# Ascending query tiles in two attention mixers, and expert items whose 32-token tails alternate with the full products

**Profile.** One profiled execution on the slowest core, in us unless ns is written; L12 is line 12 of the kernel. 1 busy time (PEld: TensorE's weight loads), 2 busy tenths in 40 slices (PEclk: granted clock), 3 DMA queues, 4 the chain that ended last, 5 costly groups with the idle time before them and its releaser, 6 DMA issues.

```text
span 2815.0 us, 38108 instructions
## 1 busy us (share of the span) xinstructions
PE 2636.8 (94%) x15278; PEld 2064.3 (73%) x15278; DVE 1359.4 (48%) x1989; ACT 1043.6 (37%) x1414; POOL 82.4 (3%) x72
## 2 busy tenths in 40 slices
PE   7999999998899999899989999988997899999994
PEld 6888888745678888586668888867765777777772
DVE  3434443633344243537634323345653666666666
ACT  3222231532232122325523212243542455555552
POOL 1000010000100000000000000000000000000000
PEclk9999999956899999999999999999999899999997
DMA  3222232100123222131112313212113577777773
GB/s 140 97 108 80 105 106 103 61 0 1 48 87 116 82 101 105 57 119 33 44 60 90 124 70 108 99 58 105 46 46 122 188 258 259 261 263 258 259 259 139
DMA packets 50174, 328.28 MB, mean 117 GB/s; under 512 B 5792, under 2 KB 5920, under 8 KB 18080
## 3 DMA queue, kind: packets, MB, share of 16 engines
q1 hardware_dynamic: 44608, 310.59, 30.6%
q0 software_dynamic: 4032, 13.88, 1.4%
q10 hardware_dynamic: 1440, 2.50, 0.3%
HBM read 317.51 MB, written 9.44 MB: 116 GB/s over the span
## 4 chain that ended last, share of the span: by engine, by line
PE 88%; DVE 5%; ACT 3%; issue 2%; DMA 1%; POOL 1%; ACTq 0%; DVEq 0%; SPq 0%; POOLq 0%
PE ps L2114 16%; PE ps L2116 16%; PE ps L2115 16%; PE ps L778 5%; PE ps L1378 4%; PE ps L1369 3%; PE ps L1379 3%; PE ps L1380 3%; PE ps L1419 2%; PE ps L1405 2%; PE ps L333 2%; PE ps L1420 1%; PE ps L1421 1%; PE ps L355 1%; PE ps L868 1%
## 5 line engine op out<-in xcount | busy, mean ns | idle before, releaser
L2114 PE MATMUL ps<-xh,wh 128*128 128x512 f32 x1472 | 584.4, 397 | 36.3 <-DVE xl L1971 13.3
L2115 PE MATMUL ps<-xl,wh 128*128 128x512 f32 x1472 | 579.7, 394 | 0.0
L2116 PE MATMUL ps<-xh,wl 128*128 128x512 f32 x1472 | 579.1, 393 | 0.0
L1737 ACT CAST wh<-raw 128x2048 fp32r<-128x2048 f32 (+3 forms) x133 | 269.4, 2025 | 361.9 <-PE ps L2116 347.3
L1742 DVE TENSOR_TENSOR wl<-raw,wh 128x2048 fp32r<-128x2048 f32 (+3 forms) x133 | 325.4, 2447 | 150.3 <-ACT wh L1737 150.3
L1594 DVE TENSOR_TENSOR wml<-raw_m,wmh 128x2048 fp32r<-128x2048 f32 (+1 forms) x146 | 307.5, 2115 | 124.6 <-ACT wmh L1454 124.6
L2114 PEld LDWEIGHTS ps<-xh,wh 128*128 128x128 f32 x1472 | 281.1, 191 | 101.5 <-issue 22.2
L2115 PEld LDWEIGHTS ps<-xl,wh 128*128 128x128 f32 x1472 | 281.2, 191 | 59.9 <-issue 1.5
L2116 PEld LDWEIGHTS ps<-xh,wl 128*128 128x128 f32 x1472 | 280.5, 191 | 59.6
L1454 ACT CAST wmh<-raw_m 128x2048 fp32r<-128x2048 f32 (+1 forms) x146 | 257.3, 1768 | 64.0 <-PE ps L1380 41.1
L2114 PE MATMUL ps<-ah,wh 128*128 128x512 f32 x528 | 205.4, 389 | 0.0
(11 more groups left out here) (330 smaller groups left out, 3762.6 us busy)
## 6 DMA issues: line engine op xcount, KB each, us to landing
raw_m<-in_moe SPq DMA_DIRECT2D x104, 1024.0 KB, 5.8
raw<-in_ffn_up SPq DMA_DIRECT2D x65, 1024.0 KB, 4.8
raw<-in_in SPq DMA_DIRECT2D x30, 1024.0 KB, 4.8
raw_m<-in_moe SPq DMA_DIRECT2D x32, 768.0 KB, 4.2
raw<-in_ffn_down SPq DMA_DIRECT2D x12, 1536.0 KB, 6.4
raw<-in_ffn_down SPq DMA_DIRECT2D x12, 1280.0 KB, 5.4
raw<-in_out SPq DMA_DIRECT2D x12, 1024.0 KB, 4.8
raw<-in_cmp SPq DMA_DIRECT2D x8, 1024.0 KB, 4.8
```

The lines of the kernel that those rows point to most:

```text
L1737: nc.scalar.copy(wh[:, slot, 0:size], raw[:, slot, 0:size]).then_inc(hi_ready, 1)
L2114: nc.tensor.matmul(dst, hi_w, hi_x, start=(k == 0), stop=False)
L2115: nc.tensor.matmul(dst, hi_w, lo_x, start=False, stop=False)
L2116: return nc.tensor.matmul(dst, lo_w, hi_x, start=False, stop=(k == last_k))
```

**Timings so far.**

| | before |
|---|---|
| time, median of 3 runs | 2814.12 us (2798.58 to 2820.8) |
| profiled execution | 2816.78 us, span 2815.0 us |
| TensorE matmul busy | 2636.8 us (94%) |
| VectorE, ScalarE busy | 1359.4 us (48%), 1043.6 us (37%) |
| chain that ended last | TensorE 88%, VectorE 5%, ScalarE 3%, issue 2%, DMA 1% |
| mean granted TensorE clock | 0.949 |

**Computes.**

```python
def hybrid_mixer(h, ...):                       # called twice
    ...
    o_cmp, p_cmp = cmp_attention(q, kc_c, vc_c)          # 31 compressed keys
    idx = select_blocks(p_cmp, s_len)                    # 16 of 8 blocks: all
    o_sel = sel_attention(q, kv(ks), kv(vs), idx)        # causal over 512 keys
    o_win = win_attention(q, kv(kw), kv(vw))             # window 512: causal too
    o_attn = g[0] * o_cmp + g[1] * o_sel + g[2] * o_win
    o_conv = short_conv(u, bg, cg, conv_w)
    return jnp.concatenate([o_attn, o_conv], axis=-1) @ w_o

def moe_swiglu(h, w_router, wg, wu, wd):        # 8 experts, 2 for each token
    ...
    for e in range(N_EXPERTS):
        out = out + gate[..., e:e + 1] * swiglu(h, wg[e], wu[e], wd[e])
```

**Modification.**

`TILES` is ascending, in both mixers of the second block: the 128-key tile comes first and the 512-key tile last. In the experts an even item now has its split products first and its tail behind them, and an odd item its tail first, so that two tails follow one another. The transposes of hidden rows, the index product and the engines' work on them move by one item.

```diff
@@ -56,7 +56,7 @@
 EXTRA = (2 * S - NE) // CAP
 PLAN = 16
 NPAD = NCMP + 1
-TILES = (3, 2, 1, 0)
+TILES = (0, 1, 2, 3)
 STEPS = 8 * NT
 DENSE = 10
 WIN = 4 * NCMP
@@ -1358,16 +1358,22 @@
 
                     grp, half = n // 2, n % 2
                     w, j = up_size(grp), grp // 2
-                    if n == 0:
-                        pe.wait_ge(e_xtail, p + 1)
-                    pe.wait_ge(e_hi, p * NI + (n + 1))
-                    if half == 0 and grp >= 2:
-                        pe.wait_ge(e_glu, p * 6 + (grp - 1))
-                    for k in range(4):
-                        both = raw_m[:, n % RAWS, 2 * w * k:2 * w * (k + 1)].rearrange("p (b c) -> p b c", b=2)
-                        for g in range(ways(j)):
-                            nc.tensor.matmul(ps[32 * g:32 * g + 32, 2 + grp % 2, 0:P], xg_tail[:, 4 * half + k],
-                                             both[:, :, HD * g:HD * (g + 1)], start=(half == 0 and k == 0), stop=(half == 1 and k == 3))
+                    def tail():
+                        if n == 0:
+                            pe.wait_ge(e_xtail, p + 1)
+                        pe.wait_ge(e_hi, p * NI + (n + 1))
+                        if half == 0 and grp >= 2:
+                            pe.wait_ge(e_glu, p * 6 + (grp - 1))
+                        for k in range(4):
+                            both = raw_m[:, n % RAWS, 2 * w * k:2 * w * (k + 1)].rearrange("p (b c) -> p b c", b=2)
+                            for g in range(ways(j)):
+                                mm = nc.tensor.matmul(ps[32 * g:32 * g + 32, 2 + grp % 2, 0:P], xg_tail[:, 4 * half + k],
+                                                      both[:, :, HD * g:HD * (g + 1)], start=(half == 0 and k == 0),
+                                                      stop=(half == 1 and k == 3))
+                        return mm
+
+                    if half:
+                        tail()
                     if n == 0:
                         pe.wait_ge(e_xlo, p * 2 + 2)
                     pe.wait_ge(e_lo, p * NI + (n + 1))
@@ -1378,6 +1384,8 @@
                         nc.tensor.matmul(dst, xg_hi[:, kk], wmh[:, n % SPLITS, cols], start=(kk == 0), stop=False)
                         nc.tensor.matmul(dst, xg_hi[:, kk], wml[:, n % SPLITS, cols], start=False, stop=False)
                         mm = nc.tensor.matmul(dst, xg_lo[:, kk], wmh[:, n % SPLITS, cols], start=False, stop=(kk == KD - 1))
+                    if not half:
+                        mm = tail()
                     mm.then_inc(e_done, 1)
 
                 def turn_hidden(j):
@@ -1407,7 +1415,7 @@
                                                       raw_m[:, n % RAWS, at:at + 256], start=(c == 0), stop=(c == FE - 1))
                         return mm
 
-                    if n > UPS:
+                    if n % 2:
                         tail()
                     pe.wait_ge(e_glo, p * 3 + (first_c // 4 + 2))
                     pe.wait_ge(e_lo, p * NI + (n + 1))
@@ -1419,19 +1427,19 @@
                             nc.tensor.matmul(dst, gg_hi[:, c], wmh[:, n % SPLITS, cols], start=(c == 0), stop=False)
                             nc.tensor.matmul(dst, gg_hi[:, c], wml[:, n % SPLITS, cols], start=False, stop=False)
                             mm = nc.tensor.matmul(dst, gg_lo[:, c], wmh[:, n % SPLITS, cols], start=False, stop=(c == FE - 1))
-                    if n == UPS:
+                    if n % 2 == 0:
                         mm = tail()
                     mm.then_inc(e_done, 1)
 
                 for n in range(UPS):
                     up(n)
-                    if n in (4, 8):
+                    if n in (5, 9):
                         turn_hidden(n // 4 - 1)
-                    if n == 6:
+                    if n == 7:
                         index(p + 1)
                 for n in range(UPS, NI):
                     down(n)
-                    if n == UPS:
+                    if n == UPS + 1:
                         turn_hidden(2)
                     if n == UPS + 1:
                         turn_x(p + 1, 0)
@@ -1483,8 +1491,8 @@
                 for n in range(NI):
                     if n % 2 == 0 and 2 <= n <= UPS:
                         silu(n // 2 - 1)
-                    if n in (5, 9, 13):
-                        hidden((n - 5) // 4)
+                    if n in (6, 10, 14):
+                        hidden((n - 6) // 4)
                     if n == 14:
                         x_hi_part(p + 1, 0)
                     if n == 16:
@@ -1655,7 +1663,7 @@
                         row = dve.value_load(plan[0:1, 0, bass.ds(p + 1, 1)], min_val=0, max_val=BLOCKS * NE - 1)
                         expert = dve.value_load(plan[0:1, 1, bass.ds(p + 1, 1)], min_val=0, max_val=NE - 1)
                         choose(p + 1, bass.ds(row, 1), bass.ds(expert, 1))
-                    if n == 7:
+                    if n == 8:
                         dve.wait_ge(e_gather, p * 32 + 32)
                         dve.wait_ge(e_sidx, p + 1)
                         indices(p + 1)
```

**Predicted.** The prediction took TensorE to bound the kernel in experts and mixers, busy 94% of the span. From 2814 us it took 21 for the experts and 6 for the mixers, giving 2787 us, range 2768 to 2806.

**Outcome.** The kernel now needs 0.6% less time.

The changed kernel takes 2796.61 us (median of 11 runs, 2772.26 to 2806.88); the kernel before took 2815.68 us in the 11 runs beside it. The ratio is 0.994, with a 95% interval of 0.9913 to 0.9967. The profiled execution took 2797.15 us, its span is 2795.3 us.

What follows compares the result with a forecast made beforehand.

Steps and rivals of the forecast that it cites:

- The price of a border: Experts, TensorE: entering and leaving a tail of 16 instructions costs about 0.34 us, saved 72 times, 24 us.
- The total for the experts: Experts: 24 us from 72 saved pairs of borders, taken as 21 because items 12 and 13 had less to save.
- I expect no new wait: Experts: splits and loads have slack of some us, so pairing the tails should bring no new wait.
- The term of the mixers: Both mixers: ascending tiles win 3 us in each, 6 in all, of some 10 us at most in each.
- what nothing hides: End of each mixer: the last exp, transposes and copies, unhidden, are four times as long with ascending tiles.
- The slow clock that the forecast wanted back: Last 8 steps of a mixer: TensorE's granted clock falls to 0.50; about 5 us at most to win in each.
- the way to a slower kernel: Mixers: clock stays low through the 512-key tile, some 20 us lost each, about 2833 us; slower by over 1%: 0.04.

Runs made afterwards that it cites:

- the changed kernel's second profile: The changed kernel run again, unedited, against the kernel before: 2799.68 us, ratio 0.9928; its profiled run took 2803.38 us.

**Why the prediction was right in its direction and size, and where it was wrong.**

The main cause of the outcome is the pairing of the tails: TensorE works through the same matmuls of the experts in 18.3 us less, because the small 128x32 products come in half as many groups. With this change alone, and the one wait it brought taken away, the experts took 555.0 us instead of 574.9 and the kernel 2796.69 us instead of 2818.18. The prediction was 2787 us with a range of 2768 to 2806; measured were 2796.61 us, 19 us less than before where 27 were forecast.

The price of a border was right. The forecast put entering and leaving a tail, the group of small products of an item, at 0.34 us. In the changed kernel a group of two tails has the same entry (0.32 us after the last product, against 0.23 between products) and the same exit (0.33 us) as a single one had, and takes 1.89 us instead of twice 1.01: 0.33 us are saved in a pair. The Trainium skill, page "TensorEngine Tiling (Array Packing)", section "Key Properties", says that changing the tiling mode drains TensorE; the trace agrees on the entry, 0.32 us into the 128x32 groups against 0.24 us into transposes, which keep the full array.

The total for the experts was near. 21 us were forecast, 18.3 us came in the profile and 19.9 us without the new wait. The length of a pass shows it directly. GpSimd's timeline, kernel before, then with the experts alone changed; a pass goes from one store of rows to the next:

```profile
2348.59 0.98 POOL L1292 DMA_INDIRECT expert_rows<-y_rows,sidx  x1 [40.34 <-DVE y_rows L1663]
...
2420.02 0.99 POOL L1292 DMA_INDIRECT expert_rows<-y_rows,sidx  x1 [40.35 <-DVE y_rows L1663]
```

```profile
2416.23 0.99 POOL L1292 DMA_INDIRECT expert_rows<-y_rows,sidx  x1 [34.88 <-DVE y_rows L1671]
...
2485.03 0.99 POOL L1292 DMA_INDIRECT expert_rows<-y_rows,sidx  x1 [34.88 <-DVE y_rows L1671]
...
2557.22 0.99 POOL L1292 DMA_INDIRECT expert_rows<-y_rows,sidx  x1 [34.88 <-DVE y_rows L1671]
```

A pass is 71.43 us before and 68.80 us after (to the second of the three stores): 2.6 us for 9 pairs, or 0.29 each instead of 0.33. Transposes and the index product explain a part: they now stand directly ahead of a split product, and there an exit of about 0.1 us is paid once more, in five places of a pass. Two items without them, from the start of a tail to that of the tail two items on, took 7.91 us before; from one group of two tails to the next they take 7.55 with the experts alone changed, so 0.36 us are saved. With the first transposes of a pass between them it was 8.46 and is 8.14, so 0.32. The pair at the passage from the up items to the down items had less to save, as only transposes stood between its tails before.

The step that said "I expect no new wait" failed. The pass that begins at 2485.03 us takes 72.19 us: in it VectorE stood 6.27 us at a small copy that waits for the stored rows of the expert before, the split of the next weights came late, and TensorE stood 3.16 us. In the kernel before VectorE stood there at most 2.9 us and TensorE never did. The forecast spoke of splits and loads having some microseconds of slack, but not of what VectorE, which makes the splits, waits for ahead of them in its own order. With the experts alone changed this cost TensorE 5.9 us in the profile; in two profiles of the changed kernel 0.9 and 4.0 us. With the copy five items later no such wait was left. Why the store is slower in some passes (in the pass named, the copy began 11.3 us after the store was issued; in one of the kernel before, 8.1 us) isn't shown.

The term of the mixers was mis-sized: 6 us forecast, 3.6 us measured (ratio 0.9989, 0.998 to 0.9999) with the order of the tiles alone; in two profiles of the changed kernel the mixers were 2.0 and 0.3 us shorter together. The mechanism was named, the size of what is given back was not counted. In the second mixer the first 24 of 32 attention steps, which carry the convolution's products, became 15.3 us shorter (119.0 to 103.7), as TensorE, busy in 96 of 100 us there, has shorter tiles; the last 8 steps and the end became 13.3 us longer (24.7 to 38.0). In those steps nothing fills TensorE's waits. Timeline of them in the changed kernel:

```profile
2079.77 0.69 DVE L1140 CUSTOM_DVE_ANT_0 sc<-ps,mask 128x512 f32<-128x512 f32 x1
...
2080.38 0.69 DVE L1140 CUSTOM_DVE_ANT_0 sc<-ps,mask 128x512 f32<-128x512 f32 x1
...
2081.13 0.80 PE L833 MATMUL ps<-kh,qh 64*128 64x512 f32 x2 [1.75 <-DVE st L1140]
...
2090.20 1.11 PE L848 MATMUL ps<-consts,sc 128*128 128x128 f32 x8 [1.53 <-ACT pt L954]
...
2094.99 1.95 PE L868 MATMUL ps<-pt,vgate 128*64 128x256 f32 x16 [0.78 <-ACT pt L954]
```

A masked maximum of a 128-key tile in the same mixer before:

```profile
2076.03 0.28 DVE L1140 CUSTOM_DVE_ANT_0 sc<-ps,mask 128x128 f32<-128x128 f32 x1
```

The scores wait for VectorE's two masked maxima of 0.69 us each, where the 128-key tile has 0.28, and behind the last scores the transposes and the last product wait for ScalarE's copies; from the last step's scores to the output projection it takes 11.4 us instead of 7.9. The forecast had what nothing hides as four times as long; it is 1.4 times.

The slow clock that the forecast wanted back came back in part: in the profile of the changed kernel the windows from 2080 and 2090 us had 0.83 and 1.00, before 0.90 and 0.50. But of the 13.3 us that the end lost this gave back little: with the order alone changed and a clock of 1.00 throughout, the end took 37.7 us, and 39.6 in the changed kernel's second profile, with 0.66 in the window from 2080 us. That the clock stays at its lower level through the whole 512-key tile, which the forecast had as the way to a slower kernel, was seen in none of these profiles.

With the smallest tile last and the others ascending, the end took 26.9 us (24.7 in the kernel before), the first 24 steps 115.6, and the mixer 142.5 us: the tile that stands in the steps without the convolution's products decides both.

**What to carry to other kernels.**

Price the borders between kinds of matmul from the distances between starts in the timeline, and lay groups of a kind side by side where data dependences allow it; a group costs by its borders, and it is the number of groups that counts. When the bounding engine gets faster, list what the engines that feed it wait for in their own order ahead of that feeding: a wait that was just hidden is the next to show, and it may be movable for nothing. Moving work to a stretch without filler is worth what the other stretch wins less what the waits of this one lose; count both from the rows of each width.

**What the runs showed of the hardware.**

Transposes in plain f32 over the full array follow a split product without a border, but the product that follows them has the exit's delay. Timeline of TensorE in the changed kernel:

```profile
2430.77 0.40 PE L1386 MATMUL ps<-wmh,xg_lo 128*128 128x512 f32 x1
2431.01 0.60 PE L1397 MATMUL ps<-consts,hm 128*128 128x128 f32 x4
2431.45 0.27 PE L1399 MATMUL ps<-consts,hm_tail 128*128 128x128 f32 x1
2431.47 0.47 PE L1384 MATMUL ps<-wmh,xg_hi 128*128 128x512 f32 x1
2431.79 0.40 PE L1385 MATMUL ps<-wml,xg_hi 128*128 128x512 f32 x1
```

They start 0.24 us after the product, as a product would (0.23), and the first product behind them is followed after 0.32 us by the second, 0.09 too late. So of a tail's border the entry (0.09 us) is seen here only ahead of the narrow column groups, and the exit (0.10 to 0.11 us behind a tail) shows also where the array stays whole and plain f32 gives way to fp32r. That it is the type and not another difference of the two products was not tried.
